# Decay sums of a state-space scan: one fp32 product per head and direction, or four wide single-pass products with the mask stationary

**Profiler page.** How to read it: one execution, slowest core, us unless ns; L and a number is a source line. 1 busy time by engine, 2 the same in 40 slices (tenths; PEclk the granted TensorE clock), 3 DMA queues, 4 the chain that set the end, 5 groups by cost and what they waited for, 6 DMA issues and landing times. The chain is left out here.

```text
span 4839.5 us, 59988 instructions
## 1 busy us (share of the span) xinstructions
PE 4250.1 (88%) x21636; PEld 3779.1 (78%) x21636; DVE 3243.5 (67%) x5829; ACT 1741.1 (36%) x3557; POOL 1404.4 (29%) x708
## 2 busy tenths in 40 slices
PE   6979999888889989869899779799998897998996
PEld 6769999888778888847777665699988886888885
DVE  4769777677678778736666530237757776788786
ACT  2131333566533333322222210223346664333333
POOL 1123455333323223201122210134543332232231
PEclk8989999999889999989999889899999998999998
DMA  5435344788899999800110111124457889999994
GB/s 203 166 136 196 136 150 148 264 303 306 303 364 357 358 366 356 330 29 36 42 42 26 40 52 52 38 101 145 144 180 297 303 306 334 370 359 352 368 356 182
DMA packets 346193, 1039.55 MB, mean 215 GB/s; under 512 B 17216, under 2 KB 197696, under 8 KB 292288
## 3 DMA queue, kind: packets, MB, share of 16 engines
q1 hardware_dynamic: 289344, 631.09, 36.5%
q0 software_dynamic: 56704, 406.87, 21.9%
HBM read 915.08 MB, written 122.16 MB: 214 GB/s over the span
## 5 line engine op out<-in xcount | busy, mean ns | idle before, releaser
L442 PE MATMUL ov_p<-acts_p,wide_v_p 128*128 128x448 f32 x6144 | 1311.2, 377 | 177.5 <-DVE acts_p L1411 177.5
L442 PEld LDWEIGHTS ov_p<-acts_p,wide_v_p 128*128 128x128 f32 x6144 | 1196.3, 195 | 292.1 <-DVE acts_p L1411 135.8
L442 PE MATMUL he_p<-h_p,wide_early_p 128*128 128x448 f32 x3456 | 697.3, 363 | 7.6 <-POOL wide_early_p L900 7.6
L442 PEld LDWEIGHTS he_p<-h_p,wide_early_p 128*128 128x128 f32 x3456 | 647.0, 188 | 52.4 <-ACT gelu_early_p L961 9.8
L442 PE MATMUL hl_p<-h_p,wide_late_p 128*128 128x448 f32 x2688 | 591.1, 377 | 15.1 <-DVE wide_late_p L1251 15.1
L442 PEld LDWEIGHTS hl_p<-h_p,wide_late_p 128*128 128x128 f32 x2688 | 513.9, 195 | 54.5 <-issue 15.5
L1099 POOL DMA_INDIRECT rows_late_p<-in_table,ids_p x128 | 318.6, 2489 | 602.0 <-DVE acc_p L1127 542.4
L900 POOL TENSOR_TENSOR wide_early_p<-ring,wide_early_p 128x1024 fp32r<-128x1024 f32 x144 | 369.3, 2565 | 399.3 <-ACT wide_early_p L956 399.3
L1378 ACT ACTIVATE acts_p<-hidden_in_p 128x448 fp32r<-128x448 f32 x256 | 148.2, 579 | 645.1 <-DVE hidden_in_p L1407 644.8
L1212 ACT ACTIVATE hot_p<-hot_p,idT_p 128x128 f32<-128x128 f32 x896 | 274.6, 389 | 289.0 <-DVE hot_p L1258 288.8
L1407 DVE TENSOR_TENSOR hidden_in_p<-hidden_in_p,gbuf_p 128x448 f32<-128x448 f32 x256 | 157.8, 616 | 309.1 <-DMA hidden_in_p<-hidden 309.1
(11 more groups left out here) (291 smaller groups left out, 6278.2 us busy)
## 6 DMA issues: line engine op xcount, KB each, us to landing
ring<-in_stream SPq DMA_DIRECT2D x162, 2048.0 KB, 10.0
gates<-staged_p SPq DMA_DIRECT2D x28, 2048.0 KB, 7.0
gbuf_p<-gates SPq DMA_DIRECT2D x64, 896.0 KB, 12.5
hidden_in_p<-hidden SPq DMA_DIRECT2D x64, 896.0 KB, 20.1
hidden<-gelu_early_p SPq DMA_DIRECT2D x144, 224.0 KB, 2.1
hidden<-gelu_late_p SPq DMA_DIRECT2D x112, 224.0 KB, 4.1
ada_ineven_in<-in_ada_rows SPq DMA_DIRECT2D x16, 1024.0 KB, 5.1
ada_inq<-in_ada_rows SPq DMA_DIRECT2D x16, 1024.0 KB, 5.0
```

The source lines that it names most:

```text
L442: last = nc.tensor.matmul(out, lhsT=w, rhs=rhs[:, c, part, cols_], start=start and n == 0, stop=stop and n == 2)
```

**Old kernel.**

| what | us |
|---|---|
| median of 3 runs | 4844.43 |
| lowest and highest | 4838.56, 4847.39 |
| the profiled execution, its own time | 4841.1 |
| its span, first to last instruction | 4839.5 |
| busy in the span: PE, DVE, ACT, POOL | 4250.1, 3243.5, 1741.1, 1404.4 |
| mean granted TensorE clock | 0.932 of full speed |

**Reference program.**

```
def segsum(a):
    # out[i, j] = sum_{j<k<=i} a_k for i >= j, else -inf
...
m = cb[:, :, None] * jnp.exp(segsum(dA))
y_diag = jnp.einsum("bgrcls,bcsgrp->bclgrp", m, xdt)
```

**Modification.** Four things change.

- The decay sums swap their operands. A 0/1 mask is stationary (`edges`, two masks of 128x128), and 512 columns, dA of four heads times a mask, are moving. dA is split into two parts of the single-pass type (`dA_hi` and the rest `dA_lo`), so a tile has 2 directions x 2 parts = 4 products of 512 columns, all into the same 512 columns of `p_seg`. The masks in `spans` and in the stationary operand change places (LE, GE in `spans`; GT, LT in `edges`).
- GpSimd writes four products of 128x512 for each tile instead of two. `spans` doubles in size and remains one buffer.
- At the start of the scan ScalarE copies dA to `dA_hi` (128x320) and the two masks to `edges`; VectorE subtracts to get `dA_lo`. TensorE waits for `edges` before its first projection block, GpSimd for `dA_lo` before tile 0 of each group.
- Some scratch tensors of `ssd_scan` are given back before the groups start.

```diff
-                spans = sb("spans", [P, 2, HPG, P], into=ph)
+                spans = sb("spans", [P, 2, 2, HPG, P], F32R, into=ph)
+                dA_hi = sb("dA_hi", [P, TILES, 2 * HEADS], F32R, into=ph)
+                dA_lo = sb("dA_lo", [P, TILES, 2 * HEADS], into=ph)
+                edges = sb("edges", [P, 2, P], F32R, into=ph)
...
                                 pool.wait_ge(S["seg"], g * TILES + (t + 1))
-                                for d, m in ((0, GT), (1, LT)):
-                                    last = p.tensor_tensor(
-                                        spans[:, d, :, :], bcast(masks[:, m, :], 1, HPG),
-                                        bcast(dA[:, t, bass.ds(g * HPG + d * HEADS, HPG)], 2, P), ALU.mult)
+                                if t == 0:
+                                    pool.wait_ge(S["dA_split"], 1)
+                                for d, m in ((0, LE), (1, GE)):
+                                    for part, of in ((0, dA_hi), (1, dA_lo)):
+                                        heads_ = of[:, t, bass.ds(g * HPG + d * HEADS, HPG)]
+                                        last = p.tensor_tensor(
+                                            spans[:, d, part, :, :], bcast(masks[:, m, :], 1, HPG),
+                                            bcast(heads_ if part else heads_.bitcast(F32), 2, P), ALU.mult)
                                 last.then_inc(S["spanned"], 1)
...
+                        pe.wait_ge(S["edges"], 1)
...
-                            for h in range(HPG):
-                                mm(p_seg[:, h * P:(h + 1) * P], lhsT=spans[:, 0, h, :], rhs=masks[:, LE, :],
-                                   start=True, stop=False)
-                                last = mm(p_seg[:, h * P:(h + 1) * P], lhsT=spans[:, 1, h, :],
-                                          rhs=masks[:, GE, :], start=False, stop=True)
+                            for d in range(2):
+                                for part in range(2):
+                                    last = mm(p_seg[:, :], lhsT=edges[:, d, :],
+                                              rhs=spans[:, d, part, :, :].rearrange("p h l -> p (h l)"),
+                                              start=d + part == 0, stop=d + part == 2)
                             last.then_inc(S["seg"], 1)
...
                         act.sem_inc(S["turned_out"], 2)
+                        a(dA_hi[:, :, :], dA[:, :, :], ACT.Copy).then_inc(S["dA_hi"], 1)
+                        for d, m in ((0, GT), (1, LT)):
+                            last = a(edges[:, d, :], masks[:, m, :], ACT.Copy)
+                        last.then_inc(S["edges"], 1)
...
+                        dve.wait_ge(S["dA_hi"], 1)
+                        v.tensor_tensor(dA_lo[:, :, :], dA[:, :, :], dA_hi[:, :, :].bitcast(F32), ALU.subtract).then_inc(S["dA_split"], 1)
```

More of the change, by code:

```diff
@@ L1474, in ssd_scan @@
                 DT_N = 96
-                wdt_s = sb("wdt_s", [P, NCH + 1, W64], into=ph)
                 dt = sb("dt", [P, TILES, W64], into=ph)
                 dA = sb("dA", [P, TILES, W64], into=ph)
[L1478 to L1481, removed]
                 decay = sb("decay", [P, TILES, 6 * HEADS], into=ph)
@@ L1486, in ssd_scan @@
                 with ExitStack() as pp:
+                    wdt_s = sb("wdt_s", [P, NCH + 1, W64], into=pp)
+                    t1, t2, t3 = (sb(f"dt_t{k}", [P, TILES, W64], into=pp) for k in range(1, 4))
+                    negA = sb("negA", [P, W64], into=pp)
                     pdt = pb("pdt", into=pp)
@@ L1602, in scan_groups @@
                     "seg", "exped", "cb", "cb_used", "mixed", "y", "y_used", "off", "st", "st_used", "states",
-                    "final", "final_out", "last_free", "dma_turns")}
+                    "final", "final_out", "last_free", "dma_turns", "dA_hi", "dA_split", "edges")}
                 def groups(eng, body):
```

**Forecast.** TensorE was taken as the engine to follow. Groups 0 to 6 (-2.64 + 2.5 + 1.2 + 0.9 each) 14 us, starts 12, last group 2, setup 1: +29 on 4841.1, 4870 us; range 4832 to 4898, forecast's own 4849 to 4891.

**After the run.** Run time stayed within half a per cent, up by 0.45%.

The changed kernel takes 4866.23 us in the median of 5 runs (4862.99 to 4872.02), the kernel before 4844.97 on the same chip: the ratio is 1.0045, 95% interval 1.003 to 1.0059, so 15 to 29 us slower. On record were 4870 us and 0.68 for slower.

The account below looks back on a forecast made before the run.

Parts of the forecast that it names:

- TensorE's part: Decay sums on TensorE: 0.88 us saved a tile, three savings counting, 2.64 us a group in groups 0 to 6.
- the first rival: TensorE decides: GpSimd's four products stay under the cover, every group gains 3.1 us, 4815 us; chance 0.12.
- GpSimd's part: Four products a tile instead of two, unhidden between tiles 1 and 2: TensorE idles 2.5 us more a group.
- always at tile 2: Sign in the profile after: TensorE's wait for `spans` up from 2.5 us to some 20, seven more times, at that tile.
- stay covered: Tile 4's sums end at 2384.75, before tile 2's y at 2384.85, so neither their saving nor their wait shows.
- VectorE at the starts of groups: Two more GpSimd products hold up VectorE at seven group starts: 1.7 us each, 12 us, between 0 and 14.
- VectorE at the ends of groups: VectorE loses turns to the extra products at a group's end: net 0.9 us later, bounds -0.5 and 1.6.
- The clock: TensorE drops to half clock after each group's new 2.5 us wait: 1.2 us a group, bounds 0 and 1.64.
- Last group and setup: Last group, without projection blocks: +2 us; setup copies on ScalarE ahead of TensorE's first block: 1 us.
- behind one product: At group starts, by the skill's port rule, VectorE should get in after a single GpSimd product, costing 1.03 us a start.
- both sums: Price of the seven group starts: 12 us as forecast, 7 us by the skill's rule alone.

Follow-up runs that it names:

- e1: Changed kernel with GpSimd's two extra products left out, the low part of `spans` written only once: 4816.56 us, ratio 0.9941, scan 577.6 us.
- e5: Changed kernel with room for six products in `spans`, a tile's first two no longer waiting for the tile before: 4856.75 us, ratio 1.0024.
- e3: Changed kernel with one more GpSimd wait: tile 0's products of each group start only after VectorE's last `xw`: 4840.16 us, ratio 0.9994.
- e4: Kernel before the change with one more GpSimd wait, tile 0's products only after VectorE's last `xw`: 4845.19 us, ratio 0.9996.
- e7: Changed kernel measured again without any edit: 4866.3 us, ratio 1.0044, scan 620.9 us.

**Why the prediction held, and where it did not.**

The forecast of slower, its size (25 us above the median of before, 20 to 21 measured) and its main cause were right: GpSimd's two extra products take more than TensorE's shorter sums give. By its own steps:

- **TensorE's part.** The sums of a tile fell by 0.78 us (1.79 to 1.01, followed by the next product), not 0.88. What the whole is worth with GpSimd held at two products is 28.2 us by e1, 4817 us in the median; the first rival, which was that case, stood at 4815.
- **GpSimd's part.** The wait at tile 2 was put at 2.5 us; it is 2.55 in group 2. The forecast that the wait would show "always at tile 2", and that the sums of tile 4 "stay covered", was wrong: it shows at tile 4 as well, 2.47 us in each of groups 0 to 6, 17 waits in all. How much of that second one is loss was not measured by itself; it takes the place of a wait for y (the waits for y fell by 16.7 us). And e5 shows that the wait for `spans` was not all loss either: without it TensorE waits longer for VectorE, and at a lower clock.
- **VectorE at the starts of groups.** 12 us were set, at seven starts; by e3 less e4 it is 15.6 in the scans and some 26 in the medians. The reading behind it was partly wrong: the rows show VectorE held at five of the seven starts, in the kernel before too, and 2.0 us longer after at each of the five (L758 3.07 to 5.05 us at most, L755 1.45 to 3.40 in group 2), 10 us in all. TensorE's wait for `xw` grew by 14.1 us. That the term came near its size is partly luck.
- **VectorE at the ends of groups.** A delay of 0.9 us was set. In group 2, from the start of tile 3's sums to y of tile 2 it took 7.34 us after (2384.33 to 2391.67) and 7.23 before (2377.62 to 2384.85): the delay is 0.1, and groups 0 to 6 all show it. `xD` did wait for a product as forecast, 1.25 us in group 2 instead of 0.41.
- **The clock.** This is the term that failed: 8.4 us were set for half clocks behind the new waits. Summed over half-microsecond windows of the scan (busy time times the share of the window at 1.2 GHz), TensorE worked 78 us at the half clock before, 80 after and 74 in e7: no difference. The wait that was to bring it, 2.55 us at tile 2, mostly did not: in five of groups 0 to 6 TensorE stayed at full speed behind it, in two it fell. The wait at tile 4, 2.47 us, was followed by the half clock in all seven; there the sums of group 2 took 2.07 us, granted 0.50. But TensorE was back at full speed for the last y of the group, 2.02 us instead of 3.24, and the old stretches at the half clock over the end of a group and the start of the next, up to 17 us, gave way to shorter ones. These rows are windows of TensorE after the change in group 2, behind the wait at tile 2, at tile 4's sums and at the last y:

```profile
2372.00:2373.00 1.00, 1.00 (x5) 1.00 0.00 0
...
2391.00:2393.00 2.00, 2.00 (x5) 0.50 0.00 0
...
2397.50:2399.50 2.00, 2.00 (x16) 1.00 0.00 0
```

- **Last group and setup.** From GpSimd's load of its states to the last y, the last group grew from 50.5 us to 53.8; 2 and, for its start, 1.7 were set. TensorE's first product came 0.5 us later behind the stage before, against 1.

The clock's 8.4 us and some 6 too many at seven ends take the forecast from 29 us to about 15. The starts and the smaller saving, at the sizes measured above, bring it back to some 20 (an estimate; the terms were not measured one by one). The scan grew by 15.5 us and the medians by 21, so the sum came out by errors that partly cancel, and that the median came closer to the forecast than the scan did is partly luck. The rule of the Trainium skill that was weighed (SBUF — State Buffer, Who interferes with whom), one whole instruction at a time, agrees with the turns at tile 2 above, where the first product takes 1.04 us, the next two, beside `mix`, 1.49 and 1.48. It names the order of issue as what decides, but not who follows when one engine has its next instruction ready, and the step from it to "behind one product" was the forecast's own. At a group's start the second L758 took up to 5.05 us in the changed kernel, 0.90 of its own and all four products. The row decides, and the price at the starts lies above both sums, by the scans as by the medians.

**What to carry to other kernels.**

Before an operand is widened to save the busiest engine time, look at who makes the operand and how many us lie between its last product and the wait: here two cheap products on an engine 21% busy cost 44 us, because they stood behind 0.06 us of slack in the middle of a group and held up VectorE at its start. Moving a helper's work out of another engine's critical stretch (e3) was worth more than a bigger buffer alone (e5), and the two together made the change pay, by 10 to 12 us of 4845. A wait that goes can leave a half clock in its place, as in e5: the time at the half clock has to be summed before and after. A half clock that follows a wait should be priced against the half clocks that the same wait removes.

**What was not expected of the hardware.**

- GpSimd's products and VectorE's instructions with SBUF operands took turns one by one in the middle of a group, but at a group's start one L758 waited through four products in a row, 4.15 us on top of its 0.90. In the last two groups, which are written out without a loop, L758 did not wait at all (1.84 us for two, in both kernels). What decides who goes first was not tried.
- Of fourteen new waits of TensorE of nearly one length, the seven at tile 2 (2.55 us) were followed by the half clock twice and the seven at tile 4 (2.47 us) every time. The length of the last wait alone did not decide.
- With two products the same blocked L758 was almost free (e4, 3.6 us of the scan), with four it cost 19.2 (0 and 26 by the medians): the price was not proportional to the time on the contended port.
